# Compressed, selected and sliding attention in another order: one query tile with both KV groups in a row

## The chip, the cores and the metric

The kernel runs on one core of a Trainium2 chip. The metric is the time of one execution on the device in microseconds (us), lower is better; the input is one sequence of 512 tokens of width 1024, in float32, through two layers.

## What is computed

Each of two layers adds a mixer and then a gated feed-forward block to the stream `x`. The mixer has 8 retention heads and 8 attention heads; the attention heads form 2 KV groups of 4 heads. Per group there are three branches: attention to 31 compressed keys, to selected blocks, and to a window. With 512 tokens all 8 blocks are selected and the window covers the whole past, so the last two branches are plain causal attention with keys of their own. What matters here of the reference:

```python
def reference(x, ...):
    for l in range(DEPTH):                                  # DEPTH = 2, SEQ = 512, D_MODEL = 1024
        h = rms_norm(x, ln_mix_pre[l])
        rq, rk, rv, rg, nq, nkv, ngate = jnp.split(h @ w_in[l], bounds, axis=-1)
        y_ret = retention(rq, rk, rv, rg)                   # 8 heads of 64
        y_nsa = nsa(nq, nkv, ngate, ...)                    # 8 heads of 64 in 2 groups
        x = x + rms_norm(jnp.concatenate([y_ret, y_nsa], axis=-1) @ w_out[l], ln_mix_post[l])
        h = rms_norm(x, ln_ffn_pre[l])
        x = x + rms_norm(conv_ffn(h, ...), ln_ffn_post[l])
    return x

def block(b):                                               # of nsa: one tile of 128 queries, both groups
    qb = q[tile b] * scale
    pc = masked_softmax(qb @ kc.T, mc);   o_cmp = pc @ vc   # compressed keys
    ps = masked_softmax(qb @ kg.T, causal); o_slc = ps @ vg # selected blocks
    pw = masked_softmax(qb @ kw.T, mw);   o_win = pw @ vw   # window
    return g0 * o_cmp + g1 * o_slc + g2 * o_win
```

## The kernel before

It is one program written out by hand: each engine (PE, the matmul engine; ACT, DVE and POOL, which work on elements; SP, which issues the DMAs) has its own list of instructions that it works through in order, and semaphores hold an instruction until what it needs is there. So the order within an engine is fixed by the loops of the source, and an instruction that waits holds everything behind it on its engine. Every matmul operand is split into a high and a low part (`_hi`, `_lo`, `KH`/`KL`, `pt_h`/`pt_l`): ACT makes the high part, DVE or POOL the rest, and PE runs two or three matmuls for one product. Weights come as a stream of chunks of 512 KB in a ring of 6 slots.

The part that the change touches is the attention of each layer, some 129 us in layer 0. It has these pieces:

- **Units.** A unit is one query tile `i` (3 to 0), one group `g` and one branch `b` (selected, window): 16 units. Tile `i` sees `128*(i+1)` keys. `UNITS` (line 345) orders them: before, group 0 with tiles 3, 2, 1, 0, then group 1.
- **Score jobs.** A job (`job_scores`, line 1525) puts the scores of one head (or of 2 or 4 heads where they fit into a bank) into one of the PSUM banks 1 to 3. Then DVE takes the row minimum (`minima`, line 1178), ACT the exponential into `E` (`exps`, line 793), and POOL scales by sum and gate (`scale`, line 589). `JOBS` lists them. The first `EARLY` jobs lie between the feature tiles of the queries (loop at line 1605), the rest at items (`UNIT_SCORES`, line 374).
- **Feature tiles.** `feature_tile` (line 1364) makes 128 columns of the projected input, 8 steps of 3 matmuls. Tiles 5, 6 and 7 are the queries of heads 2 to 7. ACT (`queries_first`, line 757) and DVE (`queries_rest`, line 1128) take them out of their bank into `QS`.
- **Items.** 48 items, `k` from 0 to 47: one block of 128 keys of one unit, or the compressed branch of one tile and group. PE turns the probabilities (`turn_p(k)`), ACT and DVE copy them out as `pt_h` and `pt_l` in two alternating buffers, PE multiplies them with the values two items later (`product(k - 2)`). Behind an item stand what the tables put there: score jobs, four steps of compressed scores of group 1 (`compressed_scores`, in front of `CMP_AT[1]`), the turns of the retention output (`turn_y`, at `Y_AT`, all four through bank 0, one after the other), and blocks of the output projection (`wo_half_0(t, c)`, at `WO_AT`: token tile `t`, chunk `c`, 6 matmuls, first half of the columns). Twelve of 16 such blocks stand at items, the last four right behind the first step of the second half.
- **Compressed softmax.** `compressed_first(g)` (line 1198) is three DVE instructions, then ACT takes the exponential, then four more DVE steps.

DVE and ACT walk the same index `k` in loops of their own (lines 851 and 1261), in this order on ACT: weight copy, `p_round(k)`, exponential of the compressed scores, `exps` of the jobs of `k - 1`, `y_round`, `out_first`, `out_round`; on DVE: `p_rest(k)`, `compressed_first`, `compressed_step`, `minima` of the jobs of `k`, `y_rest`, `out_sum`.

## Time and profile before

| what | us |
|---|---|
| median of 3 runs | 1402.4 (1402.24 to 1402.83) |
| profiled execution, its own time | 1402.94 |
| its span in the trace | 1401.1 |
| PE busy | 1354.7 |
| DVE busy | 714.2 |
| POOL busy | 700.1 |
| ACT busy | 610.6 |

Busy time counts an instruction while it runs; matmuls overlap, so the distance from one start to the next is shorter than one matmul's duration when PE has no gap. The granted clock is 1.00 at 2.4 GHz and 0.50 at 1.2 GHz. A number in square brackets at the end of a line of the timeline is the idle time of that engine just before, with the instruction that ended it. Layer 0's attention lies between 182 and 311 us, layer 1's between 870 and 1000 us.

### The profile page before, as it was taken

To read this page: it belongs to the slowest core of one execution; us is meant where nothing else is said; L and a number is where in the kernel's file an instruction comes from. 1 tells how busy PE (TensorE), PEld (TensorE's weight loads), DVE (VectorE), ACT (ScalarE), POOL (GpSimd) and SP (SyncE) were. 2 spreads that over 40 slices of the span, in tenths; PEclk is the share of its full clock that TensorE was granted. 3 is DMA by queue.
4 is the path that set the end of the run, shared out by engine and by line. 5 is a ranking of instruction groups with operands and counts; after the bars stand their busy time and mean duration, and the time that the engine had idled before them with its cause. 6 is when DMAs were issued, how large, how long until landed. Compare 5 with 4: busy or idle time off the path is not lost.

```text
span 1401.1 us, 17670 instructions
## 1 busy us (share of the span) xinstructions
PE 1354.7 (97%) x6884; PEld 1117.9 (80%) x6884; DVE 714.2 (51%) x891; ACT 610.6 (44%) x1095; POOL 700.1 (50%) x544
## 2 busy tenths in 40 slices
PE   5999998999999999999999999989999999999998
PEld 4888876778888888888878888667788888888886
DVE  4515656745544555654464075566355445456443
ACT  4224477755433333432442345676454333344221
POOL 1644677745444444544455456677435444445441
PEclk9999999999999999999999999999999999999999
DMA  5333330022333333233233334000323333332331
GB/s 202 111 106 106 107 104 16 1 91 91 93 103 91 105 91 101 83 104 103 61 109 109 105 106 136 31 16 1 120 72 114 101 91 105 91 104 91 94 102 60
DMA packets 34595, 127.18 MB, mean 91 GB/s; under 512 B 3920, under 2 KB 4304, under 8 KB 34128
## 3 DMA queue, kind: packets, MB, share of 16 engines
q1 hardware_dynamic: 34512, 126.05, 28.9%
q8 instruction: 55, 0.90, 0.3%
q14 instruction: 28, 0.23, 0.0%
HBM read 123.94 MB, written 2.10 MB: 90 GB/s over the span
## 4 chain that ended last, share of the span: by engine, by line
PE 85%; ACT 5%; DVE 4%; issue 2%; POOL 2%; DMA 1%; DVEq 0%; SPq 0%; POOLq 0%; ACTq 0%
PE bank L1700 33%; PE bank L1732 17%; PE bank L1357 15%; PE bank L1373 5%; PE bank L1597 3%; PE bank L1635 2%; PE bank L1658 1%; ACT E L806 1%; POOL w_lo L540 1%; PE bank L1659 1%; PE bank L1332 1%; PE bank L1543 1%; PE bank L1457 1%; ACT junk L644 1%; PE bank L1544 1%
## 5 line engine op out<-in xcount | busy, mean ns | idle before, releaser
L540 POOL TENSOR_TENSOR w_lo<-raw,w_hi 128x1024 fp32r<-128x1024 f32 x216 | 520.3, 2415 | 480.6 <-ACT w_hi L637 480.2
L637 ACT ACTIVATE w_hi<-raw 128x1024 fp32r<-128x1024 f32 x220 | 231.0, 1055 | 249.1 <-DMA raw<-wstream 248.9
L1700 PE MATMUL bank<-act_hi,w_hi 128*128 128x512 f32 (+1 forms) x768 | 285.8, 372 | 0.8 <-DVE act_lo L925 0.6
L1700 PE MATMUL bank<-act_hi,w_lo 128*128 128x512 f32 (+1 forms) x768 | 285.2, 371 | 0.0
L1700 PE MATMUL bank<-act_lo,w_hi 128*128 128x512 f32 (+1 forms) x768 | 285.2, 371 | 0.0
L884 ACT ACTIVATE cv<-bank,par 128x512 f32<-128x512 f32 x88 | 68.4, 777 | 286.1 <-PE bank L1700 286.1
L1293 DVE SCALAR_TENSOR_TENSOR cv<-bank,par,cv 128x511 f32<-128x511 f32 x88 | 66.0, 750 | 225.2 <-ACT cv L884 225.2
L1700 PEld LDWEIGHTS bank<-act_hi,w_hi 128*128 128x128 f32 x768 | 144.7, 188 | 26.6 <-DVE act_lo L925 1.0
L1700 PEld LDWEIGHTS bank<-act_hi,w_lo 128*128 128x128 f32 x768 | 144.7, 188 | 25.0
L1700 PEld LDWEIGHTS bank<-act_lo,w_hi 128*128 128x128 f32 x768 | 144.7, 188 | 24.9
L1357 PE MATMUL bank<-w_hi,act_hi 128*128 128x512 f32 (+1 forms) x384 | 145.6, 379 | 6.8 <-DVE w_lo L925 3.6
L1357 PE MATMUL bank<-w_lo,act_hi 128*128 128x512 f32 (+1 forms) x384 | 144.5, 376 | 0.0
L1357 PE MATMUL bank<-w_hi,act_lo 128*128 128x512 f32 (+1 forms) x384 | 144.0, 375 | 0.0
L925 DVE TENSOR_TENSOR act_lo<-gff,act_hi 128x512 fp32r<-128x512 f32 x40 | 93.2, 2342 | 87.7 <-ACT act_hi L895 87.7
L1732 PE MATMUL bank<-w_hi,act_hi 128*128 128x512 f32 x320 | 124.7, 390 | 0.0
L1732 PE MATMUL bank<-w_hi,act_lo 128*128 128x512 f32 x320 | 124.5, 389 | 0.0
L1732 PE MATMUL bank<-w_lo,act_hi 128*128 128x512 f32 x320 | 124.5, 389 | 0.0
L1302 DVE TENSOR_TENSOR gff<-cv 128x512 f32<-128x512 f32 x44 | 101.5, 2307 | 4.6 <-ACT cv L890 2.9
L925 DVE TENSOR_TENSOR pt_l<-bank,pt_h 128x512 fp32r<-128x512 f32 (+1 forms) x96 | 65.9, 688 | 72.8 <-ACT pt_h L836 72.2
L1357 PEld LDWEIGHTS bank<-w_hi,act_hi 128*128 128x128 f32 x384 | 72.6, 189 | 21.6 <-DVE w_lo L925 4.8
L836 ACT ACTIVATE pt_h<-bank 128x512 fp32r<-128x512 f32 (+1 forms) x96 | 56.7, 593 | 61.4 <-PE bank L1659 61.2
L1357 PEld LDWEIGHTS bank<-w_hi,act_lo 128*128 128x128 f32 x384 | 72.8, 190 | 12.8
(172 smaller groups left out, 2216.0 us busy)
## 6 DMA issues: line engine op xcount, KB each, us to landing
raw<-wstream SPq DMA_DIRECT2D x220, 512.0 KB, 3.6
g_all<-gains SPq DMA_DIRECT2D x2, 2048.0 KB, 7.2
x<-x_in SPq DMA_DIRECT2D x4, 512.0 KB, 8.0
x_out<-x SPq DMA_DIRECT2D x8, 256.0 KB, 2.1
const<-consts SPq DMA_DIRECT2D x1, 1030.0 KB, 14.3
g_all<-gains SPq DMA_DIRECT2D x1, 512.0 KB, 5.5
par<-pars SPq DMA_DIRECT2D x2, 235.0 KB, 3.6
const<-consts SPq DMA_DIRECT2D x1, 224.0 KB, 5.6
```

The lines of the kernel that those rows point to most:

```text
L540: nc.gpsimd.tensor_tensor(w_lo[:, s, :], raw_slot(s), r32(w_hi[:, s, :]), ALU.subtract)\
L637: nc.scalar.activation(w_hi[:, s, :], raw_slot(s), ACT.Copy).then_inc(hi_ready, 1)
L836: nc.scalar.activation(pt_h[0:rows, k % 2, :], bank[0:rows, PT_BANK(k), :], ACT.Copy)\
L884: nc.scalar.activation(cv[:, p, s, :], bank[:, u, :], ACT.Identity, bias=w2[:, col:col + 1, 3], scale=w2[:, col:col + 1, 2])\
L925: return nc.vector.tensor_tensor(out, a, b, ALU.subtract)
L1293: nc.vector.scalar_tensor_tensor(out=y[:, 1:SEQ], in0=u[:, 0:SEQ - 1], scalar=taps[:, col:col + 1, 1], in1=y[:, 1:SEQ], op0=ALU.mult, op1= ...
L1302: nc.vector.tensor_tensor(gff[:, it * 2 + p, :], cv[:, p, 0, :], cv[:, p, 1, :], ALU.mult).then_inc(g_ready, 1)
L1357: last = mm(bank[:, b0 + t, 0:width], a, b, start=(k == 0 and n == 0), stop=(k == KD - 1 and n == 2))
L1373: last = mm(bank[:, F_BANK[f], :], a, v, start=(k == 0 and n == 0), stop=(k == KD - 1 and n == 2))
L1597: last = mm(bank[:, t, :], a, b, start=(k == 0 and n == 0), stop=(k == KD - 1 and n == 2))
L1700: last = mm(bank[:, b, first:end], a, v, start=(k == 0 and n == 0), stop=(k == KD - 1 and n == 2), skip_group_check=True)
L1732: last = mm(bank[:, t + 4 * half, :], a, b, start=(k == 0 and n == 0), stop=(k == TAIL_K[-1] and n == 2))
```

## The change

The units are sorted by tile first: tile 3 with group 0 and group 1, then tile 2, and so on. For that the queries of group 1 must be there from the start, so feature tile 7, which stood behind items 1 to 8, moves into the loop in front of the items (24 steps in place of 16), into bank 6. `EARLY` falls from 16 to 12 jobs, all of tile 3; four jobs of tile 3 go to items 1 to 4. The compressed scores of group 1 go from items 18 to 21 to items 2 to 5, the turns of the retention output from items 10, 12, 14, 16 to 8, 10, 12, 14. Blocks of the projection stand from item 16 on, twelve as before, and those of tile 3 with the attention's half of the columns (`c` 2 and 3) come at items 26 and 28 in place of 38 and 39. The number of instructions of each kind on PE is the same.

```diff
-EARLY = 16
+EARLY = 12
-F_BANK = (0, 1, 1, 7, 4, 5, 0, 0)
+F_BANK = (0, 1, 1, 7, 4, 5, 0, 6)
...
-        JOBS = [(n, r, 1) for p in range(2) for n in range(4) for r in (2 * p, 2 * p + 1)]
+        JOBS = [(n, r, 1) for units, p in (((0, 1), 0), ((0, 1), 1), ((2, 3), 0), ((2, 3), 1))
+                for n in units for r in (2 * p, 2 * p + 1)]
...
-        CMP_BANK, CMP_AT = (7, 0), (0, 22)
-        Q7_AT = 1
-        Y_AT = (10, 12, 14, 16)
+        CMP_BANK, CMP_AT = (7, 0), (0, 6)
+        Y_AT = (8, 10, 12, 14)
...
-        UNITS = [(i, g, b) for g in range(NKV) for i in reversed(range(T)) for b in range(2)]
-        query_tile = lambda v: (T - 1 - v % T, v // T)
+        UNITS = [(i, g, b) for i in reversed(range(T)) for g in range(NKV) for b in range(2)]
+        query_tile = lambda v: (T - 1 - v // NKV, v % NKV)
...
                 for z in range(EARLY):
                     if z == 1:
                         hidden(1)
+                    if z in (3, 8):
+                        queries_first(5 if z == 3 else 6)
+                    exps(z)
+                    if z == 2:
+                        compressed_keys()
+                    if z == 4:
+                        compressed_values()
                     if z == 6:
-                        queries_first(5)
-                    exps(z)
-                    if z == 4:
-                        compressed_keys()
-                    if z == 8:
-                        compressed_values()
-                    if z == 10:
                         hi(l, C_WO)
-                queries_first(6)
+                queries_first(7)
...
                 for z in range(EARLY):
                     minima(z)
-                    if z == 4:
+                    if z == 2:
                         compressed_rests()
-                    if z == 6:
+                    if z == 3:
                         queries_rest(5)
-                    if z == 8:
+                    if z == 5:
                         compressed_values_rest()
-                compressed_first(0)
-                queries_rest(6)
+                    if z == 7:
+                        queries_rest(6)
+                    if z == 10:
+                        compressed_first(0)
+                queries_rest(7)
...
                 def turn_y(n):
                     if n == 0:
                         pe.wait_ge(y_step, upto(y_step, l, 8))
-                        pe.wait_ge(q_l, upto(q_l, l, 8))
+                        pe.wait_ge(c_step, upto(c_step, l, 7 + 3))
...
-                for n in range(2 * KD):
+                for n in range(3 * KD):
                     if n == KD:
                         pe.wait_ge(kc_f, upto(kc_f, l, 1))
+                    if n == 2 * KD:
+                        pe.wait_ge(y_step, upto(y_step, l, 8))
                     feature_tile(l, 5 + n // KD, range(n % KD, n % KD + 1))
...
-                    if Q7_AT <= k < Q7_AT + KD:
-                        if k == Q7_AT:
-                            pe.wait_ge(q_l, upto(q_l, l, 6))
-                        feature_tile(l, 7, range(k - Q7_AT, k - Q7_AT + 1))
```

Three places show how the lists of instructions change. First PE where the early loop ends and the items begin (the hand-over). `E` is turned (`bank<-const,E`), `act_hi,w_hi` is a step of a feature tile, `causal_b,ident_b` opens a score job. Before:

```order
L1564 MATMUL bank<-KcL,QS 128x32
L1635 MATMUL bank<-const,E 128x128 [waits p_scaled,vc_f,q_l]
L1635 MATMUL bank<-const,E 128x128 [waits p_scaled] x3
L1635 MATMUL bank<-const,E 128x128 [waits vc_f,q_l]
L1635 MATMUL bank<-const,E 128x128 x3
L1373 MATMUL bank<-act_hi,w_hi 128x512 [waits lo_ready,q_l]
L1373 MATMUL bank<-act_lo,w_hi 128x512
L1373 MATMUL bank<-act_hi,w_lo 128x512
```

and now:

```order
L1543 MATMUL bank<-KL,QS 128x512
L1632 MATMUL bank<-const,E 128x128 [waits p_scaled,vc_f,q_l]
L1632 MATMUL bank<-const,E 128x128 [waits p_scaled] x3
L1632 MATMUL bank<-const,E 128x128 [waits vc_f,q_l]
L1632 MATMUL bank<-const,E 128x128 x3
L1537 MATMUL bank<-causal_b,ident_b 128x128 [waits q_l,e_done]
L1542 MATMUL bank<-KH,QS 128x512
L1543 MATMUL bank<-KL,QS 128x512
L1632 MATMUL bank<-const,E 128x128 [waits ptl]
```

Before, a step of tile 7, whose bank waits for the copies of tile 6, stands behind the first two turns; now a score job of heads 6 and 7, which waits for the copies of tile 7, stands there.

Second DVE at the same place. `s_bias` is a row minimum, `c_stat` opens the compressed softmax, `QS` is the rest of a query tile, `pt_l` the rest of an item. Before:

```order
L1186 TENSOR_REDUCE s_bias<-bank 128x1 [waits s_done] x7
L1203 TENSOR_REDUCE c_stat<-bank 128x16 [waits cs_done]
L1205 TENSOR_SCALAR c_stat<-c_stat 128x16 [waits c_step]
L1207 TENSOR_TENSOR cE<-bank,c_stat 128x512 [waits c_step]
L1131 SCALAR_TENSOR_TENSOR QS<-bank,QS 64x512 [waits q_h]
L1131 SCALAR_TENSOR_TENSOR QS<-bank,QS 64x512
L925 TENSOR_TENSOR pt_l<-bank,pt_h 128x512 [waits pth] x3
```

and now:

```order
L1184 TENSOR_REDUCE s_bias<-bank 128x1 [waits s_done] x3
L1201 TENSOR_REDUCE c_stat<-bank 128x16 [waits cs_done]
L1203 TENSOR_SCALAR c_stat<-c_stat 128x16 [waits c_step]
L1205 TENSOR_TENSOR cE<-bank,c_stat 128x512 [waits c_step]
L1184 TENSOR_REDUCE s_bias<-bank 128x1 [waits s_done]
L1129 SCALAR_TENSOR_TENSOR QS<-bank,QS 64x512 [waits q_h]
L1129 SCALAR_TENSOR_TENSOR QS<-bank,QS 64x512
L923 TENSOR_TENSOR pt_l<-bank,pt_h 128x512 [waits pth] x2
```

The three instructions of the compressed softmax came behind the last minimum; now they stand in front of it, and the rest of tile 7 comes behind both.

Third PE at the end of the items (`bank<-const,cE` turns the last compressed item, `w_hi,act_hi` is a projection block). Before:

```order
L1629 MATMUL bank<-const,cE 32x128 [waits c_step,ptl]
L1629 MATMUL bank<-const,cE 32x128 x3
L1658 MATMUL bank<-pt_h,VS 128x512 [waits ptl,of_done]
L1659 MATMUL bank<-pt_l,VS 128x512
L1597 MATMUL bank<-w_hi,act_hi 128x512 [waits lo_ready]
L1597 MATMUL bank<-w_lo,act_hi 128x512
L1597 MATMUL bank<-w_hi,act_lo 128x512
L1597 MATMUL bank<-w_hi,act_hi 128x512
L1597 MATMUL bank<-w_lo,act_hi 128x512
L1597 MATMUL bank<-w_hi,act_lo 128x512
L1658 MATMUL bank<-pt_h,VS 128x512 [waits ptl]
L1659 MATMUL bank<-pt_l,VS 128x512
```

and now:

```order
L1626 MATMUL bank<-const,cE 32x128 [waits c_step,ptl]
L1626 MATMUL bank<-const,cE 32x128 x3
L1655 MATMUL bank<-pt_h,VS 128x512 [waits ptl,of_done]
L1656 MATMUL bank<-pt_l,VS 128x512
L1655 MATMUL bank<-pt_h,VS 128x512 [waits ptl]
L1656 MATMUL bank<-pt_l,VS 128x512
L1655 MATMUL bank<-pt_h,VcS 128x512 [waits ptl,vc_l]
L1656 MATMUL bank<-pt_l,VcS 128x512
L1356 MATMUL bank<-w_hi,act_hi 128x512 [waits ptl,lo_ready]
```

Before, a block of the projection stands between the last turn and the last two products; now the last three products follow each other, and the second half of the projection comes right behind.

## Rows read from the trace of the kernel before

**Rows 1.** page: the span, then the chain that ended last

```profile
span 1401.1 us, 17670 instructions
...
PE 85%; ACT 5%; DVE 4%; issue 2%; POOL 2%; DMA 1%; DVEq 0%; SPq 0%; POOLq 0%; ACTq 0%
```

**Rows 2.** windows, layer 0: us, busy us of PE, PEld, DVE, ACT, POOL, then granted clock

```profile
182.00:208.00 26.00, 24.94 (x144) 18.23 (x143) 13.09 (x25) 17.79 (x42) 18.50 (x22) 1.00 0.24 77
208.00:230.00 22.00, 19.77 (x117) 15.78 (x117) 13.82 (x24) 14.57 (x41) 15.97 (x18) 0.92 0.08 25
230.00:252.00 22.00, 18.07 (x113) 12.71 (x112) 16.75 (x28) 17.77 (x45) 16.77 (x25) 1.00 0.08 24
252.00:282.00 30.00, 29.70 (x184) 22.60 (x183) 20.96 (x39) 20.42 (x52) 20.14 (x27) 1.00 0.01 1
282.00:311.00 29.00, 28.05 (x154) 21.44 (x153) 14.01 (x24) 14.38 (x42) 12.25 (x21) 1.00 0.31 110
```

**Rows 3.** waits of PE, layer 0: engine line <- releaser: total us, times, longest

```profile
PE bank L1373 <- DVE QS L1131: 2.2, 1, 2.2
PE bank L1576 <- DVE act_lo L925: 1.7, 3, 0.6
PE bank L1576 <- DVE QS L1131: 1.6, 1, 1.6
```

**Rows 4.** timeline of PE, early part: start, us, operation

```profile
197.54 0.39 PE L1373 MATMUL bank<-act_hi,w_hi 128*128 128x512 f32 x1
...
198.24 0.23 PE L1538 MATMUL bank<-causal_b,ident_b 128*128 128x128 bf16 x1
...
198.83 0.23 PE L1538 MATMUL bank<-causal_b,ident_b 128*128 128x128 bf16 x1
```

**Rows 5.** timeline of ACT, early part and hand-over

```profile
200.43 0.69 ACT L806 ACTIVATE E<-bank,s_bias 128x512 f32<-128x512 f32 x1 [1.00 <-DVE s_bias L1186]
...
209.07 1.20 ACT L760 ACTIVATE QS<-bank 64x512 fp32r<-64x512 f32 x2
```

**Rows 6.** timeline of DVE, early part and hand-over [idle before <- releaser]

```profile
199.73 1.89 DVE L1186 TENSOR_REDUCE s_bias<-bank 128x1 f32<-128x512 f32 x3
...
208.63 0.69 DVE L1203 TENSOR_REDUCE c_stat<-bank 128x16 f32<-128x512 f32 x1 [0.24 <-PE bank L1564]
...
210.30 1.41 DVE L1131 SCALAR_TENSOR_TENSOR QS<-bank,QS 64x512 fp32r<-64x512 f32 x2
```

**Rows 7.** timeline of PE at the hand-over

```profile
208.44 1.09 PE L1635 MATMUL bank<-const,E 128*128 128x128 f32 x8
211.77 0.80 PE L1373 MATMUL bank<-act_hi,w_hi 128*128 128x512 f32 x1 [2.23 <-DVE QS L1131]
```

**Rows 8.** windows of PE alone: us, busy, granted clock; layer 0, then layer 1

```profile
211.50:215.00 3.50, 3.23 (x10) 0.52 0.00 0
...
921.50:925.00 3.50, 3.31 (x13) 0.52 0.00 0
```

**Rows 9.** timeline of PE at the turns of the retention output

```profile
235.70 0.60 PE L1635 MATMUL bank<-const,E 128*128 128x128 f32 x4
...
236.61 0.23 PE L1538 MATMUL bank<-causal_b,ident_b 128*128 128x128 bf16 x1
...
237.94 0.66 PE L1576 MATMUL bank<-const,qr 128*128 128x128 f32 x4 [0.58 <-DVE act_lo L925]
...
242.18 0.66 PE L1576 MATMUL bank<-const,qr 128*128 128x128 f32 x4 [0.57 <-DVE act_lo L925]
```

**Rows 10.** timeline of PE, one projection block, then two late items

```profile
263.07 0.40 PE L1597 MATMUL bank<-w_hi,act_hi 128*128 128x512 f32 x1
...
264.46 0.60 PE L1635 MATMUL bank<-const,E 128*128 128x128 f32 x4
...
305.03 0.60 PE L1635 MATMUL bank<-const,E 128*128 128x128 f32 x4
...
307.57 0.61 PE L1629 MATMUL bank<-const,cE 128*32 128x128 f32 x4 [0.38 <-DVE pt_l L925]
```

More of the change, by code:

```diff
@@ L298, in build @@
         heads_through = [EXP_NO[n, r + count - 1] for n, r, count in JOBS]
-        PAIRS = [(0, 0), (1, 0), (2, 0), (3, 0), (0, 1), (1, 1), (2, 1), (3, 1)]
+        PAIRS = [(0, 0), (1, 0), (0, 1), (1, 1), (2, 0), (3, 0), (2, 1), (3, 1)]
         PAIRS += [(n, p) for n in range(4, NU) for p in range(2)]
@@ L326, in build @@
         stored = sem("stored", 0)
-        S_BANK = lambda z: 1 + z % 3 if z < 38 else 1 + z % 2 if z < 42 else 1
+        S_BANK = lambda z: 1 + z % 3 if z < 32 else 1 + z % 2 if z < 40 else 1
         LAST_IN_BANK = lambda z: max(y for y in range(z) if S_BANK(y) == S_BANK(z))
@@ L332, in build @@
         HALF_0_FIRST, HALF_0 = (0, 3, 2, 1), (3, 2, 1, 0)
-        CMP_BANK, CMP_AT = (7, 0), (0, 22)
-        Q7_AT = 1
-        Y_AT = (10, 12, 14, 16)
-        WO_AT = {24: [(0, 0)], 26: [(0, 1)], 28: [(3, 0)], 31: [(3, 1)], 36: [(2, 0)], 37: [(2, 1)], 38: [(3, 2)],
-                 39: [(3, 3)], 41: [(1, 0)], 43: [(1, 1)], 44: [(2, 2)], 47: [(2, 3)]}
+        CMP_BANK, CMP_AT = (7, 0), (0, 6)
+        Y_AT = (8, 10, 12, 14)
+        WO_AT = {16: [(0, 0)], 19: [(0, 1)], 22: [(3, 0)], 24: [(3, 1)], 26: [(3, 2)], 28: [(3, 3)], 32: [(2, 0)],
+                 34: [(2, 1)], 37: [(2, 2)], 39: [(2, 3)], 41: [(1, 0)], 43: [(1, 1)]}
         ff_hi = lambda k: g_hi[:, k, :] if k < 2 else act_hi[:, (k - 2) % KD, :]
         ff_lo = lambda k: g_lo[:, k, :] if k < 2 else act_lo[:, (k - 2) % KD, :]
-        WO_CHUNK_AT = {1: C_WO + 1, 8: C_WO + 2, 17: C_WO + 3, 27: C_WO + 4, 33: C_WO + 5}
-        UNITS = [(i, g, b) for g in range(NKV) for i in reversed(range(T)) for b in range(2)]
-        query_tile = lambda v: (T - 1 - v % T, v // T)
+        WO_CHUNK_AT = {4: C_WO + 1, 11: C_WO + 2, 17: C_WO + 3, 30: C_WO + 4, 38: C_WO + 5}
+        UNITS = [(i, g, b) for i in reversed(range(T)) for g in range(NKV) for b in range(2)]
+        query_tile = lambda v: (T - 1 - v // NKV, v % NKV)
         ITEMS = []
@@ L370, in build @@
             last_user[slot] = n
-        UNIT_SCORES = {4: (3, 4), 5: (5, 6), 6: (7,), 7: (9,), 8: (11, 12, 13, 14), 9: (15, 16, 17, 18),
-                       10: (19, 20, 21, 22), 11: (23, 24, 25, 26), 12: (28, 30), 13: (32, 34), 14: (36,), 15: (38,)}
+        UNIT_SCORES = {2: (1, 2), 3: (3, 4), 4: (5, 6, 7, 8), 5: (9, 10, 11, 12), 6: (13, 14, 15, 16), 7: (17, 18, 19, 20),
+                       8: (21, 23), 9: (25, 26), 10: (27, 28), 11: (29, 30), 12: (32,), 13: (34,), 14: (36,), 15: (38,)}
         SCORES_AT = {}
@@ L379, in build @@
                 SCORES_AT[EARLY + len(SCORES_AT)] = at
-                assert at >= last_turn(E_AFTER[n]) and at + 4 <= UNIT_ITEMS[n][0], n
+                assert (E_AFTER[n] is None or at >= last_turn(E_AFTER[n])) and at + 4 <= UNIT_ITEMS[n][0], n
         assert len(SCORES_AT) + EARLY == len(JOBS)
@@ L861, in _ @@
                         exps(z)
-                    if k == Q7_AT + 8:
-                        queries_first(7)
                     if k in Y_AT:
@@ L1583, in wo_half_0 @@
                         pe.wait_ge(y_l, upto(y_l, l, 4))
-                        if t == 0:
-                            pe.wait_ge(c_step, upto(c_step, l, 7 + 3))
-                        else:
+                        if t:
                             z = max(z for z in range(len(JOBS)) if S_BANK(z) == t)
@@ L1589, in wo_half_0 @@
                     if c == 2:
-                        pe.wait_ge(ol_done, upto(ol_done, l, T + T - t))
+                        pe.wait_ge(ol_done, upto(ol_done, l, NKV * (T - t)))
                     for kk in range(2):
@@ L1601, in wo_half_0 @@
                         last.then_inc(wo_done, 1)
-                EARLY_AFTER = {1: (0,), 2: (1,), 3: (2,), 4: (3,), 5: (4,), 6: (5,), 7: (6,), 8: (7,), 10: (8,), 11: (9, 10),
-                               12: (11,), 13: (12,), 14: (13,), 15: (14, 15)}
-                for n in range(2 * KD):
+                EARLY_AFTER = {1: (0,), 3: (1,), 5: (2,), 7: (3,), 10: (4,), 11: (5,), 13: (6,), 15: (7,), 18: (8,), 20: (9,),
+                               22: (10,), 23: (11,)}
+                for n in range(3 * KD):
                     if n == KD:
                         pe.wait_ge(kc_f, upto(kc_f, l, 1))
+                    if n == 2 * KD:
+                        pe.wait_ge(y_step, upto(y_step, l, 8))
                     feature_tile(l, 5 + n // KD, range(n % KD, n % KD + 1))
@@ L1614, in _ @@
                         second_layer()
-                    if n >= 12:
+                    if 12 <= n < 16:
                         compressed_scores(0, n - 12)
@@ L1648, in product @@
                         else:
-                            pe.wait_ge(y_step, upto(y_step, l, 8))
+                            pe.wait_ge(q_l, upto(q_l, l, 8))
                     if n is None:
```

6 lines of the change are left out of this document (1 added, 5 removed).

## Prediction

> **What bounds the kernel now.** I read the chain that ended last first: 85% of it is PE [rows 1], so time is saved only where PE stands still or runs slowly. Next the windows over the attention of layer 0 [rows 2]: PE is busy all but 1.06 us of the early part (182 to 208), 2.23 us of the hand-over (208 to 230), 3.93 us of the turns (230 to 252), 0.30 and 0.95 us of the two later stretches, 8.5 us in 129. No other engine is full: DVE has its densest stretch at the turns, 16.75 of 22 us. The waits of PE say for whom it stands still [rows 3]: 2.2 us once for the rest of a query tile at the hand-over, 1.6 us once for the rest of tile 7 before the first turn of the retention output, 1.7 us in three parts for that turn's own copies. After the hand-over the clock falls to its lower level, 1.2 GHz, for about 3.3 us in each layer: the window reads 0.52 [rows 8]. Layer 1 shows it a second time, after the wait for tile 7 (same rows). Work at half pace for 3.3 us costs 1.65 us. Outside the attention the change moves nothing.
>
> **Full pace.** A feature step takes 0.70 us and a score job of 512 keys 0.59 us, from start to start [rows 4]. Turn and product of an item take 235.70 to 236.61 = 0.91 us [rows 9]; a projection block 263.07 to 264.46 = 1.39 us [rows 10]. The sum of PE's work is the same in both kernels, so I count only lost time, per layer.
>
> **The early part, -1.06 before.** There are now 24 steps for 12 jobs in place of 16 for 16, so DVE and ACT have more time for each job. That hides the first of the two old waits. But job 8 is the first with group 1's queries. It waits for the copies of tile 6, which ACT starts only behind the exponential of job 7. Its path: 0.3 us until the minimum starts (the job that PE begins at 198.83 and that takes 0.59 ends at 199.42, DVE starts at 199.73) [rows 4, 6], 0.70 to the exponential, 0.68 for it [rows 5, 6], 1.20 for the copy on ACT, 1.41 for the rest on DVE, 0.1 around them: 4.4 us. PE has 0.8 us of compressed scores and three steps, 2.1 us, to do: 1.4 us of wait. By the same path job 4 waits some 0.3 us for tile 5. So 1.7 us in place of 1.4 (the 1.06 counted idle and the slow starts behind it): **+0.35 us**, between 0 and 1.4.
>
> **The hand-over.** Before, two turns take 0.8 us from 208.44 on, and the next matmul starts at 211.77 [rows 7]: 2.5 us lost. On DVE the three instructions of the compressed softmax take 208.63 to 210.30 = 1.67 us, and the query rest stands behind them [rows 6]. In the changed kernel PE holds at item 1, at a score job of heads 6 and 7, until tile 7 is copied, and all later turns are queued behind it, so ACT and DVE get no items to work on. The path from the end of job 10: 0.3 to the minimum, 0.6 for it, 1.67 for the compressed softmax, 0.70 for the minimum of job 11 and the step to ACT, 0.68 for its exponential, 1.20 and 1.41 for the copies of tile 7, 0.1 between: 6.65 us. PE has a step (0.70), job 11 (0.59) and two turns (0.8) in that time, 2.1 us: 4.5 us lost in place of 2.5: **+2.0 us**. The nearest rows give the ends: 0 if the compressed softmax ran before job 10's scores came, 2.7 with slow starts.
>
> *A rule against it.* The DVE minima stand 0.6 us apart while one takes 0.69: three in 1.89 us [rows 6]. The Trainium skill, page "VectorE: DVE Perf Modes", section "The DRAIN you can't avoid", says the next operation does not start until the pipe is empty, some 0.27 us less than the operation's own duration later. By that an estimate for the path would be about 2.5 us longer and the time near 1410. The trace disagrees: the three instructions of 0.69, 0.17 and 0.69 us fit into 1.67.
>
> **The wait for tile 7** before the first turn (1.6 us, with a slow start 2.0) is gone: **-2.0 us**. What was behind it is late next. Group 1's compressed softmax now stands on DVE at item 6, and the first turn waits for it. I walked items 6 to 16 through the three queues, with 0.6 us for each copy or minimum on DVE, 0.55 for each on ACT. The three instructions hold DVE for 1.67 us, ACT waits for them with its exponential and has the job's exponentials behind it. The first turn starts 4.2 us after item 6, the next ones follow after 5.3, 4.7 and 4.05 us, and the first projection block 4.05 us behind the last. Today's distance is 237.94 to 242.18 = 4.24 us [rows 9], with one job of 512 keys at each item. In sum 22.3 us for 17.1 us of PE work, 5.2 lost. Before, four distances lost 0.75 us each beyond the work between them, and the softmax, then at item 22 beside projection blocks, about 1.2 us more in slow items: 4.2. So **+1.0 us** against the 2.0 gained; bounds -1 (nothing but the old distances) and +3 (the four distances all 5.3).
>
> **Later items.** Before, items 27 to 43 have runs of four without a projection block and lose about 1.5 us beyond their work. In the new table no such run is longer than three, and I find 0.7 lost: **-0.8 us**, between -1.5 and 0.
>
> **The end.** Today two late items without a block take 305.03 to 307.57 = 2.54 us for 1.82 of work [rows 10], since a product waits for copies of a turn two items back, and a block behind the last turn covers the rest. Now items 44 to 47 are all without one: I count 2.4 us lost there in place of 1.7: **+0.7 us**, between 0 and 1.5. Everything behind (the last four blocks, the second half) keeps its order. POOL's splits and DMA loads keep slack: tile 7's chunk is split before the early part begins, and scaling the four moved heads ends ten items ahead of their turn.
>
> **Sum.** 0.35 + 2.0 - 2.0 + 1.0 - 0.8 + 0.7 = +1.25 us per layer, 2.5 us for two. For the clock I take no change: one low stretch behind each hand-over, and among the new waits of about 1.4 us one more in one layer, as today. The profiled execution took 1402.94 us (1401.1 of span and 1.8 around it): 1405.4. It lies 0.5 above the median, so against 1402.4 the forecast is **1404.8 us**.
>
> **Rivals.**
> 1. *The clock makes it slower.* The hand-over keeps PE still for 4.3 us where it was 2.23, and each layer has three waits near 1.4 us. One wait of 1.65 us lowered the clock in layer 1 and the same wait in layer 0 did not. Each further low stretch costs 1.65 us; three of them, one more at each hand-over and one at the turns, give 1404.8 + 5 = 1409.8. It decides as soon as the windows show more than three low stretches in all. Against it: four idle gaps of 0.6 us in 230 to 252 left the clock at 1.00 [rows 2]. On "TensorE: Matmul & The Clock Gate", section "A second HAM failure mode", the Trainium skill says that small gaps between groups of matmuls make the clock swing; in that stretch the trace disagrees.
> 2. *The turns go better than I walked, and it is faster.* If the group-1 softmax hides in the first distance, items 6 to 16 lose 2.5 us less per layer; with layer 1's second low stretch gone, 1404.8 - 5 - 1.65 = 1398.2. For it: the jobs there are 384 keys wide, no longer 512. Against it: DVE is the densest there already.
> 3. *It does not do what it says.* Twelve of 16 blocks stood at items before and do now, and the last four keep their place, so the projection may follow its tile earlier without ending earlier, and if the longer hand-over is paid by the wait for tile 7 the time stays at 1402.5.
>
> **How the numbers follow.** Forecast 0.44 (1401.5 to 1408), rival 1 0.22, rival 2 0.22, rival 3 0.12. A measurement can tell about 0.2%, 2.8 us, from no change: 1399.6 to 1405.2. Two thirds of the forecast and rival 3 lie within, the rest of the forecast and rival 1 above, rival 2 below: faster 0.22, same 0.41, slower 0.37. With either rival left out the range would miss more than 2 in 10, so it runs from rival 2's 1398 to rival 1's 1410.
>
> **What would show it.** In the new trace: a wait of PE for the query rest of 4.0 to 4.6 us at item 1 and one near 1.3 at job 8; no wait for tile 7 at the first turn, but distances of 5.3 to 4.0 between turns; two or three gaps of 0.3 to 0.9 in front of the last products. I am wrong on the main term if the wait at item 1 is under 3 us, and on the turns if their distances stay at 4.2.

## The result: slower by 1.0%, more than the range allowed

| | before | changed |
|---|---|---|
| median, us | 1402.6 (1402.24 to 1404.56) | 1417.1 (1415.99 to 1418.69) |
| ratio to before, 95% interval | | 1.0104 (1.0086 to 1.0121) |
| profiled execution: own time, span | 1402.94, 1401.1 | 1418.69, 1416.9 |
| length of the attention, layer 0 | 129.03 | 138.32 |
| length of the attention, layer 1 | 130.59 | 136.37 |

The length of the attention goes from the first two feature steps of tile 5 that follow each other (182.05 before, 183.66 changed) to the first matmul of the second half of the projection (311.08 and 321.98). The two layers became 9.3 and 5.8 us longer. Of the 15.8 us between the spans, 1.6 more lie ahead of the first attention and 0.9 fewer behind it, so the attention is 15.1 of it. The 1.6 us ahead are none of the change: behind a wait of PE of 2.6 us that ends near 31.5 in both kernels, the granted clock was 0.50 for 3.4 us in this execution and 1.00 in that of before. I forecast +1.25 us per layer, and 1410 as the upper end.

The page of the changed kernel, span and chain, answers to [rows 1]; PE's share of the chain is 84% in place of 85%, and the chain is longer:

```profile
span 1416.9 us, 17648 instructions
...
PE 84%; DVE 5%; ACT 5%; POOL 2%; issue 2%; DMA 1%; DVEq 0%; SPq 0%; POOLq 0%; ACTq 0%
```

The windows of PE in the changed kernel, layer 0, cut where its own stages begin (early part, hand-over and first items, turns, two stretches of later items, end): window, its length, PE busy, granted clock, share and rate of the DMAs. Compare [rows 2]:

```profile
183.66:214.63 30.97, 29.46 (x159) 1.00 0.26 82
214.63:234.67 20.04, 15.36 (x82) 0.74 0.09 27
234.67:258.88 24.21, 19.84 (x124) 1.00 0.00 1
258.88:286.46 27.58, 27.25 (x167) 1.00 0.00 1
286.46:313.11 26.65, 24.30 (x146) 1.00 0.23 86
313.11:321.98 8.87, 7.18 (x35) 1.00 0.32 100
```

PE stands still for 4.7 us in the second window and its clock is 0.74 on average; 4.4 us in the third; and 2.35 us in the fifth, where the kernel before lost 0.95 with the end counted in [rows 2]. The waits of PE in this stretch, against [rows 3]:

```profile
PE bank L1537 <- DVE QS L1129: 6.2, 3, 4.7
PE bank L1573 <- DVE act_lo L923: 3.3, 3, 1.7
PE bank L1537 <- ACT E L806: 2.7, 4, 1.3
```

The first row is the hand-over and jobs 4 and 8, the second the turns of the retention output, and the third is score jobs that wait for an exponential: two waits of 1.10 and 1.25 us in the later items and two of under 0.2. The kernel before has one such wait, 0.6 us in the early part, and none in the later items.

**Lost time, stage by stage.** To set the forecast's terms against the trace I went through PE's timeline group by group (a feature step, a job, a turn, a product, a block) and took, from each distance to the next start, the shortest distance that its kind has with nothing in its way (0.70, 0.59, 0.36, 0.56, 1.39 us and so on). What is left is lost time. Its sums reproduce the longer attention within 0.25 us per layer.

| lost, us | before L0, L1 | changed L0, L1 | difference | forecast |
|---|---|---|---|---|
| early part | 1.8, 1.8 | 2.3, 2.3 | +0.5, +0.6 | +0.35 |
| hand-over and first items, without the slow clock | 2.7, 3.2 | 5.1, 5.1 | +2.4, +2.0 | +2.0 |
| slow clock (all stretches) | 1.6, 3.1 | 4.3, 2.3 | +2.7, -0.8 | 0 |
| wait for tile 7 and turns | 5.6, 5.2 | 5.6, 5.6 | 0.0, +0.4 | -1.0 |
| later items | 2.1, 2.1 | 4.3, 4.4 | +2.2, +2.3 | -0.8 |
| end | 1.4, 1.4 | 2.5, 2.5 | +1.1, +1.1 | +0.7 |
| sum | 15.1, 16.7 | 24.2, 22.2 | +9.1, +5.6 | +1.25 |

The hand-over and the early part came as worked out. The later items came out on the other side, the turns gave nothing, and the clock took 1.9 us over both layers where nothing was allowed for.

### The profile page after: what moved, and what is told of

It is laid out like the page before. It is cut to its first block, busy times and chain, and to the rows that moved or that the text cites. A ratio compares the mean times of both kernels' runs of the same rounds, so it can differ in the third digit from the quotient of the medians.

```text
span 1416.9 us, 17648 instructions
## 1 busy us (share of the span) xinstructions
PE 1358.1 (96%) x6884; PEld 1121.1 (79%) x6884; DVE 716.2 (51%) x891; ACT 610.2 (43%) x1095; POOL 701.5 (50%) x544
## 4 chain that ended last, share of the span: by engine, by line
PE 84%; DVE 5%; ACT 5%; POOL 2%; issue 2%; DMA 1%; DVEq 0%; SPq 0%; POOLq 0%; ACTq 0%
PE bank L1693 32%; PE bank L1725 17%; PE bank L1356 15%; PE bank L1372 4%; PE bank L1592 3%; PE bank L1632 2%; PE bank L1655 1%; ACT E L806 1%; POOL w_lo L540 1%; PE bank L1542 1%; PE bank L1656 1%; PE bank L1543 1%; PE bank L1331 1%; PE bank L1456 1%; PE bank L1561 1%
```

## The experiments

The table gathers the runs. The lengths of the attention are those of the profiled executions, the ratios are to the kernel before on the same chip. The slow stretch is the time in which the granted clock was at its lower level, 1.2 GHz, behind the hand-over, in steps of 0.25 us; by the same steps the changed kernel, as profiled first, has 10.5 and 7.0. The steps say a little too much: by the mean clock of its window below, a stretch of 3.75 is 3.45 us long and one of 10.5 is 10.3, so 3.5 and 3.75 stand for the same length.

| run | attention L0, L1 | slow stretch L0, L1 | median | ratio (interval) |
|---|---|---|---|---|
| e8 changed kernel again | 135.7, 138.3 | 3.75, 10.5 | 1418.5 | 1.0110 (1.0093 to 1.0127) |
| e1 extra matmuls at the hand-over | 134.2, 134.1 | none | 1411.7 | 1.0072 (1.0051 to 1.0092) |
| e2 tile 7 copied first | 131.4, 134.6 | none, 7.0 | 1408.7 | 1.0050 (1.0032 to 1.0068) |
| e12 tile 6 copied first | 134.2, 134.2 | 3.5, 3.75 | 1410.7 | 1.0061 (1.0046 to 1.0076) |
| e3 two blocks an item later | 135.6, 133.3 | 10.5, 7.0 | 1412.8 | 1.0080 (1.0060 to 1.0101) |
| e6 turns two items later | 140.3, 137.5 | 10.5, 3.5 | 1419.2 | 1.0118 (1.0098 to 1.0138) |
| e10 chunks split later | 137.9, 137.8 | 10.25, 10.5 | 1419.1 | 1.0114 (1.0095 to 1.0132) |
| e7 last two blocks later | 139.5, 136.9 | 10.5, 7.0 | 1418.4 | 1.0112 (1.0093 to 1.0131) |
| e4 before, with extra matmuls | 127.7, 127.7 | none | 1398.9 | 0.9985 (0.9972 to 0.9999) |
| e11 before, two blocks earlier | 130.9, 130.9 | none | 1408.6 | 1.0052 (1.0032 to 1.0072) |
| e5 three edits together | 128.8, 128.8 | none | 1400.8 | 0.9988 (0.9977 to 0.9998) |
| e9 all edits together | 125.8, 125.8 | none | 1395.9 | 0.9954 (0.9940 to 0.9968) |

### The slow clock: e1, e4, e8

My theory after the result was that the slow stretch behind the hand-over had been taken too short. The rival was that it belongs to the work there, or that only the wait counts. e1 fills the wait with matmuls:

```
+                def keep_busy(b, count):
+                    for _ in range(count):
+                        mm(bank[:, b, :], QS[:, 0, 0:P], KH[:, 0, :], start=True, stop=True, skip_group_check=True)
...
                 for k in range(NI):
                     turn_p(k)
+                    if k == 1:
+                        keep_busy(0, 20)
```

> The changed kernel with 20 extra matmuls of 512 columns on PE behind the second turn, into a bank that is free there; nobody reads them. They take 20 x 0.233 = 4.7 us, as long as PE stood idle at the hand-over (4.7 us in each layer), so the wait itself stays. Theory (the clock term was mis-sized): what falls away is the stretch at 1.2 GHz behind the wait, 220.35 to 229.55 in layer 0 and 917.5 to 922.4 in layer 1, that is 9.2 and 4.9 us of work at half pace or 4.6 + 2.4 = 7.0 us: 1417.1 - 7 = 1410, granted clock 1.00 there. Rival (the slow stretch belongs to the work behind the wait, or the wait is all that counts): no change, 1417 within 1.5.

e4 does the same to the kernel before, with `keep_busy(6, 10)` behind the second turn and `keep_busy(7, 7)` in front of the first turn of the retention output, each behind a wait until its bank is free:

> The kernel before with extra matmuls of 512 columns that nobody reads: 10 behind the second turn of the items (2.3 us, the wait for the rest of tile 6 is 2.2) and 7 in front of the first turn of the retention output (1.6 us, the wait for the rest of tile 7 is 1.6). Theory (the slow stretches come from PE standing still): the three of before, 3.3 us at half pace each, go, 3 x 1.65 = 5.0 us: 1397.6. Rival: the clock falls all the same, 1402.5; or the fillers lie longer than the waits, 1403 to 1405.

> The changed kernel itself, on the same chip as the three others, so that they can be compared with it: ratio to the kernel before 1.0104 as measured, with the slow stretches of 7 to 10 us behind the hand-over in both layers. A rival to my reading of those stretches is that they are an accident of one execution: then the clock is 0.996 or more and the time near 1411 in most of the five.

The windows of PE alone behind the hand-over, layer 0 and then layer 1 (length, busy, granted clock): the changed kernel as profiled first,

```profile
219.50:229.50 10.00, 9.15 (x34) 0.50 0.01 2
915.50:922.50 7.00, 4.99 (x18) 0.51 0.00 0
```

then e1,

```profile
219.50:229.50 10.00, 10.00 (x69) 1.00 0.00 0
912.50:922.50 10.00, 10.00 (x71) 1.00 0.01 2
```

then e8, the changed kernel a second time:

```profile
221.75:225.50 3.75, 3.75 (x14) 0.54 0.02 4
914.75:925.25 10.50, 9.43 (x36) 0.51 0.01 2
```

In e1 the fillers ran from 215.04 to 219.95, the next job began when it had begun before, and the clock stayed at 1.00 in both layers. The attention became 4.15 and 2.3 us shorter, 6.4 of the expected 7.0, and the time was 1411.7 where I had 1410. So the slow stretch behind a wait of 4.7 us is the answer to PE standing still, and it is a cost of its own beside the wait. A part of it can cost nothing: in layer 1 of the changed kernel it began at 915.5, 2.0 us before PE went on at 917.51.

In e4 the three slow stretches of before, two of them in [rows 8], went, and both layers took 127.74 us, 1.3 and 2.85 less than before. Of the time only 2.1 us went at the median, where I had expected 5, since six of the 17 executions of before beside it had e4's mean clock of 0.998 themselves and took 1398.1 to 1400.2. So some executions of the kernel before have less slow clock by themselves, and the fillers make that the rule: all 11 of e4 had a mean clock of 0.997 or more, and 8 of the 17 beside it.

e8 settles the rival that the long stretch was an accident of one execution: all of its executions had a mean clock of 0.992 or 0.993, as those of the changed kernel had. But its size isn't a property of the wait: the same wait of 4.7 us was followed by 10.5 and 7.0 us of slow clock in one execution and by 3.75 and 10.5 in another.

Nor does every wait bring a slow stretch. The seven traces with a wait of 4.65 to 4.68 us at the hand-over have one in each of their 14 layers, begun in the wait or within 0.4 us behind it. Of the four shorter waits of the kernel before (2.23 and 1.65 us in each layer) three have one. In e11, a variant of the kernel before (below), the same four have none. The first two of them, PE in layer 0:

```profile
211.05 0.50 PE L1373 MATMUL bank<-act_hi,w_hi 128*128 128x512 f32 x1 [2.23 <-DVE QS L1131]
...
231.73 0.63 PE L1576 MATMUL bank<-const,qr 128*128 128x128 f32 x4 [1.64 <-DVE QS L1131]
```

The first matmul behind the wait takes 0.50 us here and 0.80 in [rows 7]. For waits of this size e4 therefore shows that the clock stays up with the fillers, and not that it would have fallen each time without them.

### The hand-over and the early part: e2, e12

```
+                    if z == 10:
+                        queries_first(7)
                     exps(z)
...
-                queries_first(7)
...
-                    if z == 10:
+                    if z == 8:
                         compressed_first(0)
```

> The changed kernel with the two things moved that stand in front of the copies of query tile 7: ACT copies tile 7 ahead of the exponential of job 10 (it came behind that of job 11), and the compressed softmax of group 0 comes on DVE behind the minimum of job 8 (it came behind that of job 10). Theory (the path that I summed, softmax, minimum, exponential, copies, is the wait): the copies end about 216.9 in place of 220.2, the wait falls from 4.7 to 1.6 us, -3.1 per layer, and a shorter slow stretch behind it, 1.65 us or nothing in place of 4.6 and 2.4, gives 3.5 to 7 more: 1417 - 6 - 3.5 = 1407, down to 1404. Rival (item 1 then waits for something else, the scaled probabilities or the bank of job 9): the wait stays over 3.5 us and the time above 1413.

PE of the changed kernel at the hand-over (start, length, operation, idle time before), the answer to [rows 7]:

```profile
214.63 1.03 PE L1632 MATMUL bank<-const,E 128*128 128x128 f32 x8
220.35 0.27 PE L1537 MATMUL bank<-causal_b,ident_b 128*128 128x128 bf16 x1 [4.68 <-DVE QS L1129]
```

and of e2:

```profile
214.38 1.03 PE L1633 MATMUL bank<-const,E 128*128 128x128 f32 x8
216.86 0.22 PE L1538 MATMUL bank<-causal_b,ident_b 128*128 128x128 bf16 x1 [1.44 <-DVE QS L1130]
```

The wait fell from 4.68 to 1.44 us (1.6 expected), so the path that I had summed is the wait. The two edits were made together, and what each of them gave was not told apart. The clock did what no theory of mine says. Windows of e2, layer 0 and layer 1:

```profile
217.00:228.00 11.00, 10.67 (x77) 1.00 0.02 4
908.50:915.50 7.00, 7.00 (x28) 0.51 0.01 2
```

The same wait, 1.44 us in one layer and 1.45 in the other, left the clock alone in the first and halved it for 7 us in the second.

```
-                    if z in (3, 8):
+                    if z in (3, 7):
                         queries_first(5 if z == 3 else 6)
```

> The changed kernel with the copies of tile 6 on ACT ahead of the exponential of job 7 (they came behind it). Theory (job 8 waits 1.25 us because the copies of tile 6 start only behind that exponential): the copies end about 2 us earlier, the wait goes, 1.4 us per layer with the slow start: 1417.1 - 2.8 = 1414. Rival (the exponential of job 7, now later, holds up what follows): 1416 to 1418.

In e12 the wait of job 8 is gone (job 4's 0.25 and the hand-over's are left), as the path through the exponential of job 7 had it. The gain was 4.1 and 2.2 us per layer, more than the 1.4 expected. The windows of e12 show where the rest came from:

```profile
216.75:220.25 3.50, 3.50 (x12) 0.51 0.02 5
909.50:913.25 3.75, 3.75 (x14) 0.54 0.00 0
```

The hand-over's wait is the same 4.7 us, and the slow stretch behind it is 3.5 and 3.75 us in place of 7 to 10. All executions of e12 had a mean clock of 0.995 or 0.996. What differs ahead of the fall is one wait of 1.25 us, which ends 6.8 us before PE stops at the hand-over.

### The later items: e3, e11

PE of the changed kernel at the first of the two waits (a product, then job 41), and at the second (job 42):

```profile
292.70 0.40 PE L1656 MATMUL bank<-pt_l,VS 128*128 128x512 f32 x1
294.19 0.39 PE L1537 MATMUL bank<-causal_b,ident_b 128*128 128x512 bf16 x1 [1.10 <-ACT E L806]
...
299.91 0.39 PE L1537 MATMUL bank<-causal_b,ident_b 128*128 128x512 bf16 x1 [1.25 <-ACT E L806]
```

ACT at the first: the copy of item 33, then the first and the last of the four exponentials of job 40:

```profile
292.14 0.60 ACT L836 ACTIVATE pt_h<-bank 128x512 fp32r<-128x512 f32 x1 [2.54 <-PE bank L1656]
292.63 0.36 ACT L806 ACTIVATE E<-bank,s_bias 128x128 f32<-128x128 f32 x1
...
293.66 0.38 ACT L806 ACTIVATE E<-bank,s_bias 128x128 f32<-128x128 f32 x1
```

Jobs 40 to 43 all go to bank 1. This is a part of the change that the diff ahead of the prediction does not show:

```diff
-        S_BANK = lambda z: 1 + z % 3 if z < 38 else 1 + z % 2 if z < 42 else 1
+        S_BANK = lambda z: 1 + z % 3 if z < 32 else 1 + z % 2 if z < 40 else 1
```

The blocks of token tile 2 collect in bank 2, and the first of them stands at item 32 in place of 36, so from there on bank 2 holds no more scores. Before, only jobs 42 and 43 followed each other in one bank. So job 41 waits until the exponentials of job 40 have emptied it. On ACT these stand behind the copy of item 33, and that copy had waited 2.54 us, because block (2,0) stood on PE in front of the turn and product that it needs. e3 puts the blocks one item later:

```
-        WO_AT = {..., 32: [(2, 0)], 34: [(2, 1)], 37: [(2, 2)], 39: [(2, 3)], 41: [(1, 0)], 43: [(1, 1)]}
+        WO_AT = {..., 33: [(2, 0)], 35: [(2, 1)], 37: [(2, 2)], 39: [(2, 3)], 41: [(1, 0)], 43: [(1, 1)]}
```

> The changed kernel with two projection blocks one item later: (2,0) from item 32 to 33, (2,1) from 34 to 35. Theory (jobs 40 to 43 all use bank 1; the exponentials of a job stand on ACT behind the copy of the next item, and with the block in front of that item's turn, job 41 and job 42 wait 1.10 and 1.25 us): the two waits go, 2.7 us per layer with the slow starts, time 1417.1 - 5 = 1412. Rival (the waits only move to the next job or to the copies of the items without a block): 1416 to 1418.

Both waits went and none came in their place. The block now covers the exponentials; PE and ACT of e3:

```profile
292.38 0.40 PE L1655 MATMUL bank<-pt_l,VS 128*128 128x512 f32 x1
292.62 0.39 PE L1536 MATMUL bank<-causal_b,ident_b 128*128 128x512 bf16 x1
```

```profile
290.38 0.60 ACT L835 ACTIVATE pt_h<-bank 128x512 fp32r<-128x512 f32 x1 [1.13 <-PE bank L1655]
...
291.90 0.38 ACT L805 ACTIVATE E<-bank,s_bias 128x128 f32<-128x128 f32 x1
```

The attention became 2.7 and 3.0 us shorter, as expected, with the same slow stretches as in the changed kernel. e11 puts the cause into the kernel before:

```
-        WO_AT = {..., 36: [(2, 0)], 37: [(2, 1)], 38: [(3, 2)], ...}
+        WO_AT = {..., 35: [(2, 0)], 36: [(2, 1)], 38: [(3, 2)], ...}
```

> The kernel before with the blocks (2,0) and (2,1) one item earlier, at 35 and 36 in place of 36 and 37, so that only one block lies between job 42 (item 36) and job 43 (item 38), and it stands in front of the turn of item 37, as in the changed kernel. Theory (what makes the last score jobs wait is where the blocks stand, not the order by query tile): job 43 waits for the exponentials of job 42, 1.1 to 1.25 us, where before had no wait, 1.3 us per layer: 1402.4 + 2.6 = 1405. Rival (the wait belongs to the new order, its jobs and buffers): none, 1402.4.

The waits of PE in e11, 282 to 302:

```profile
PE bank L1597 <- ACT E L806: 1.7, 1, 1.7
PE bank L1538 <- ACT E L806: 1.2, 1, 1.2
```

The second row is job 43, 1.24 us, as expected. The first wasn't: block (2,0) at 35 comes before the exponentials have emptied its own bank, and waits 1.7 us. Together the attention is 3.2 us longer than that of e4, which has no slow stretch either. The profiled execution took 1404.25 us; the other three took 1406.9 to 1411.0 at mean clocks of 0.995 to 0.998, and no trace shows what they add, so the median of 1408.6 against the expected 1405 is explained in part. What e3 and e11 show together is that the place of the blocks is enough to take this wait away in the new order and to make it in the old one. A table that leaves two banks to these jobs in the new order was not run.

### The turns: e6, e10

```
-        Y_AT = (8, 10, 12, 14)
+        Y_AT = (10, 12, 14, 16)
...
-        WO_AT = {16: [(0, 0)], 19: [(0, 1)], 22: [(3, 0)], ...
+        WO_AT = {18: [(0, 0)], 20: [(0, 1)], 22: [(3, 0)], ...
```

> The changed kernel with the turns of the retention output two items later, at 10, 12, 14, 16 as in the kernel before, and the first two blocks at 18 and 20 in place of 16 and 19. Theory (the distances of 5.12 and 5.13 us between the turns come from the DVE steps of the compressed softmax of group 1, which lie at items 6 to 11 in between): the first distance that still has them is one, the others go to 4.1 or 4.2, so 1.0 to 1.8 us less lost per layer and 2 to 3.6 us in all: 1417.1 - 3 = 1414. Rival (the distances are set by ACT's copies and exponentials at every item, whatever DVE does): they stay near 5.1 and the time at 1417.

This theory fell. The distances went from 5.12, 5.13 and 4.09 us to 6.17, 4.84 and 4.04, and the wait of 2.40 us in front of the second turn was followed by a slow stretch of its own (0.51 from 250.00 to 253.50). What makes a distance long lies at items 10 to 12 and now fell into one distance. e10 moves the weight chunks away from there:

```
-        WO_CHUNK_AT = {4: C_WO + 1, 11: C_WO + 2, 17: C_WO + 3, 30: C_WO + 4, 38: C_WO + 5}
+        WO_CHUNK_AT = {4: C_WO + 1, 18: C_WO + 2, 22: C_WO + 3, 30: C_WO + 4, 38: C_WO + 5}
```

> The changed kernel with the splits of the third and fourth projection chunk at items 18 and 22 in place of 11 and 17. Theory on the turns of the retention output: ACT makes the high part of a weight chunk (1.05 us) at index 10 right in front of the second turn's copy, and DVE multiplies the compressed probabilities at index 11 in front of the rest (1.11 us there, 0.68 elsewhere); the first of the two goes, and the wait of 1.7 us in front of the third turn falls to 0.7, the distance from 5.13 to 4.1: 1 us per layer, 2 in all, 1417.1 - 2 = 1415. Rival (DVE's steps of the compressed softmax alone set it, as I wrote of the turns two items later, which fell): distance 5.1, time 1417.

The second distance fell from 5.13 to 4.70, the wait from 1.7 to 1.27: under half of what I expected. DVE between these turns, in the changed kernel: the copy of item 11, the last step of the compressed softmax, the minimum, the rest of the turn:

```profile
246.29 0.69 DVE L923 TENSOR_TENSOR pt_l<-bank,pt_h 128x512 fp32r<-128x512 f32 x1 [0.66 <-ACT pt_h L836]
246.90 1.11 DVE L1259 TENSOR_TENSOR cE<-cE,c_rec 128x512 f32<-128x512 f32 x1
247.93 0.54 DVE L1184 TENSOR_REDUCE s_bias<-bank 128x1 f32<-128x384 f32 x1
248.40 0.67 DVE L923 TENSOR_TENSOR act_lo<-bank,act_hi 128x512 fp32r<-128x512 f32 x1
```

and in e10, the same but for the first:

```profile
246.72 0.68 DVE L1259 TENSOR_TENSOR cE<-cE,c_rec 128x512 f32<-128x512 f32 x1
247.31 0.55 DVE L1184 TENSOR_REDUCE s_bias<-bank 128x1 f32<-128x384 f32 x1
247.78 0.68 DVE L923 TENSOR_TENSOR act_lo<-bank,act_hi 128x512 fp32r<-128x512 f32 x1
```

All of the 0.43 us gained is in the multiplication, 0.68 in place of 1.11. That ACT's weight copy went brought nothing by itself: the rest of the turn stands on DVE behind the copy of the next item, that multiplication and a minimum, whenever its own input is ready. Which of these would have to move to bring the distance to the 4.2 of before was not tried. The time did not follow: the median was 1419.1 against 1415 expected, and in the profiled execution the slow stretch of layer 1 was 10.5 us long in place of 7.0.

### The end: e7

```
-                 34: [(2, 1)], 37: [(2, 2)], 39: [(2, 3)], 41: [(1, 0)], 43: [(1, 1)]}
+                 34: [(2, 1)], 37: [(2, 2)], 39: [(2, 3)], 43: [(1, 0)], 46: [(1, 1)]}
```

> The changed kernel with its last two blocks at items 43 and 46 in place of 41 and 43. Theory (the last items lose time because a product waits for the copies of a turn two items back and no block lies between): the 2.5 us lost in items 44 to 47 fall to 1.3, items 40 to 42 lose 0.3 more: 0.9 per layer, 1.8 in all: 1415.3. Rival (the end is bound by the copies in any case): 1417.

The rival was right. The end lost 2.5 us as before the edit, and items 40 to 42, now without a block, lost 1.2 more, 1.07 of it in one wait of PE for a copy's rest (309.20). Three late items in a row without a block cost about as much in the one place as in the other; with 12 blocks, the gap that was filled opened another.

### Together: e5, e9

e5 is e2 and e3 with 7 extra matmuls at the hand-over; e9 adds e12, e10 and blocks at 18, 20, 24, 26, 28, 33, 35, 37, 39, 41, 43 and 46.

> The changed kernel with three edits: tile 7 copied ahead of the exponential of job 10 and the softmax behind the minimum of job 8; the two projection blocks at items 33 and 35; and 7 extra matmuls that nobody reads (1.6 us) in the 1.8 us of PE standing still that are left at the hand-over. Theory (the terms add): lost time of layer 0 falls from 24.2 to 24.2 - 3.2 (wait) - 4.3 (slow clock) - 2.7 (bank waits) = 14.0 us, of layer 1 from 22.3 to 22.3 - 3.2 - 2.3 - 2.7 = 14.1; before had 15.1 and 16.7, with 4.7 us of slow clock in them. So 1402.4 - 3.7 = 1398.7 against the runs of before that have the slow stretches, and 1 us more than those that have none. Rival (the gains overlap, a later wait takes them): 1403 or more.

> All that the runs so far point to, in the changed kernel: tile 7 and tile 6 copied ahead of an exponential (of job 10 and of job 7), the softmax of group 0 behind the minimum of job 8, 7 extra matmuls that nobody reads at the hand-over, the splits of the third and fourth projection chunk at items 18 and 22 in place of 11 and 17, and blocks at 18, 20, 24, 26, 28, 33, 35, 37, 39, 41, 43, 46. From the 14.6 us that the run with three edits lost in layer 0: 1.5 less at job 8, 1.0 at the turns, 0.8 in front of the first block, 0 to 0.7 at the end: 10.6 to 11.3 per layer, where before lost 15.1 and 16.7. Theory (the terms add): 1402.4 - 10 = 1392 to 1394. Rival (a run of items without a block costs the same wherever it is put, and the turns keep their distance): 1399.

The terms nearly add. e5 came 2 us above the forecast, and its gain on before, 0.02 to 0.23%, is at the edge of what can be told. e9 takes 125.8 us per layer, 3.2 and 4.8 fewer than before, and is faster than both kernels: 1395.9 us, ratio 0.9954, against 1392 to 1394 expected. The new order by query tile is thus no obstacle to a faster kernel; the tables around it were. Whether the order itself gains anything is not shown: e9 is 1.9 us per layer below e4, the old order with fillers alone, and the old order with its own copies and blocks moved as far was not run.

## Why the prediction was wrong, point by point

- **Later items, -0.8 forecast, +2.2 and +2.3 measured: the largest error, 6.1 us over both layers.** I walked these items by one limit, a product that waits for the copies of a turn two items back. The limit that decided is another, which I put at nothing without a reason: jobs 40 to 43 in one bank, each waiting for the exponentials of the one before. In the kernel before only jobs 42 and 43 followed each other in a bank, and two blocks lay between them and hid it. The change left one between jobs, in front of the turn on which ACT's copy, and behind it the exponentials, depend. e3 and e11 show it from both sides. The gain that I had forecast was there under it: e3 gave back 2.7 of the 4.3 us lost, and the 1.6 left are 0.5 less than before. The trace of before has no such wait in these items, but the table of blocks and `S_BANK` held all that the walk needed.
- **Turns, -1.0 forecast, 0 and +0.4 measured: 2.4 us.** The walk of the changed kernel was good: first turn 4.21 us after item 6 (4.2 forecast), distances 5.12, 5.13, 4.09 and 4.18 (5.3, 4.7, 4.05, 4.05). It lost 5.6 us where I had 5.2. The larger part of the error is in what I set against it: I gave before 6.2 us of loss, 1.2 of it for slow items at its softmax beside projection blocks. Those items lose 0.2, and the whole is 5.6 and 5.2.
- **Clock, no change forecast, +2.7 and -0.8 measured: 1.9 us.** I named the mechanism as rival 1, but counted stretches of 3.3 us, as in [rows 8], and asked how many there would be. There were fewer (two in place of three) and each was two to three times as long. That a stretch could be longer than the ones that the trace showed was not among my bounds.
- **Hand-over, +2.0 forecast, +2.4 and +2.0 measured.** Right. The wait was 4.68 us where I had 4.3 idle, and the path from the end of job 10 took 7.0 us (213.34 to 220.35) where I had 6.65. One instruction of the softmax took 0.66 in place of 0.17 us, since POOL was at work (below). Against that, the minimum started after 0.2 us where I had 0.3: in the row that I took the 0.3 from, DVE was still at another instruction. The minimum ahead of the softmax still starts it 0.61 us after its own start, so the rule that I had weighed there is not what made it longer.
- **Early part, +0.35 forecast, +0.5 measured.** Right: job 8 waited 1.25 us for the copies of tile 6 (1.4 forecast) and job 4 0.25 (0.3), and e12 shows the path.
- **End, +0.7 forecast, +1.1 measured.** Right in kind, a little small: 2.5 us lost in place of the 2.4 that I counted, with gaps of 0.56, 0.32 and 0.73 us in front of the last turns and products, and 1.4 before where I had 1.7.

Of the rivals, the first had the right sign and a part of the cause, though what was to decide it, more than three low stretches, did not come; the second and the third are out. The upper end of the range was rival 1 alone: no rival said that the table of blocks could cost time, since I took its term for a gain.

## What to carry to other kernels

When work that fills gaps is moved, walk every wait that it may have covered, not only those that show in the old trace: a wait of zero there may be two blocks of cover. For a buffer used by several jobs in a row, write down what empties it and what stands ahead of that on its engine. And where a long wait of TensorE can't be avoided, its price is the wait and the slow clock behind it; a few matmuls that nobody reads bring the second part back.

## What the runs showed of the hardware that I had not expected

**The length of a slow stretch.** PE's clock fell to 1.2 GHz in or behind waits of 1.45 to 4.7 us, and the stretch lasted from 3.3 to 10.3 us, in part begun within the wait: in the windows shown PE was busy from 4.99 of 7.00 us up to all of it. In steps of 0.25 us the same wait of 4.7 us had 3.75, 7.0 and 10.5 us of it in the changed kernel, and 3.5 and 3.75 when a wait of 1.25 us that ended 6.8 us ahead of it was gone. Waits of 1.44 us (e2, layer 0), of 1.64 and 2.23 us (e11) and of 1.7 us (in front of the third turn of the changed kernel) left the clock at 1.00. With the wait at the hand-over filled by matmuls no stretch was seen in the attention of e1, e4, e5 and e9. What sets the length, and which of the shorter waits bring a stretch, stays open.

**DVE and POOL hold each other up.** DVE at the hand-over of the changed kernel, the three softmax instructions, and POOL at the same time:

```profile
214.15 0.68 DVE L1201 TENSOR_REDUCE c_stat<-bank 128x16 f32<-128x512 f32 x1
214.86 0.66 DVE L1203 TENSOR_SCALAR c_stat<-c_stat 128x16 f32<-128x16 f32 x1
215.56 0.69 DVE L1205 TENSOR_TENSOR cE<-bank,c_stat 128x512 f32<-128x512 f32 x1
```

```profile
213.96 1.54 POOL L603 TENSOR_SCALAR E<-E,s_rec,gate 128x512 f32<-128x512 f32 x2
```

The second instruction works on 16 columns and took 0.17 us in the kernel before. Here it ends at 215.52, and POOL's scaling at 215.50. In e2, e5 and e9, where the softmax is done before that scaling begins, it took 0.17 or 0.18 us. The multiplication of the compressed probabilities at 246.90 is the same case: 1.11 us in the changed kernel, where POOL splits a weight chunk at that time and the multiplication ends 0.6 us behind the split, 1.48 us in e6 under the same split, and 0.68 in e10 and e9, where the split is elsewhere. The kernel before has one as well, 0.88 us at 272.24, which also ends 0.6 us behind a split. The split of the changed kernel, and a DVE reduction that runs under a scaling of POOL (240.84 to 242.16):

```profile
245.07 2.39 POOL L540 TENSOR_TENSOR w_lo<-raw,w_hi 128x1024 fp32r<-128x1024 f32 x1
```

```profile
241.07 0.66 DVE L1246 TENSOR_REDUCE c_rec<-cE 128x16 f32<-128x512 f32 x1
```

The Trainium skill, page "SBUF — State Buffer", section "SBUF: two separate sides", says that these two engines share a pair of ports as an exclusive lock, held for a whole instruction, which a DVE operation needs in a two-port mode or with two operands in SBUF. The trace agrees for long POOL instructions: both of these DVE instructions read SBUF alone, and the first one above, which reads a bank, kept its usual 0.68 us under the same scaling, as did the reduction, which reads one operand from SBUF. It doesn't bear the rule out for short ones: in the kernel before the same 16-column instruction took its 0.17 us at 209.36 inside a POOL instruction of 0.70 us that had begun at 209.26.
